# Softmax weights divided before their transpose, and value products written into transposed rows, in the mixers of the second block

**Trace summary.** The page is one execution under the profiler, slowest core; times in us unless marked ns, Lnnn a source line. Parts: engine busy times, 40 slices in busy tenths (PEclk is TensorE's granted clock), DMA queues, the critical chain, the costliest instruction groups (busy, mean ns, idle before and its releaser), DMA issues.

```text
span 1617.7 us, 27627 instructions
## 1 busy us (share of the span) xinstructions
PE 1578.3 (98%) x10342; PEld 1346.9 (83%) x10342; DVE 1219.2 (75%) x1499; ACT 1007.9 (62%) x1391; POOL 25.9 (2%) x37
## 2 busy tenths in 40 slices
PE   7999999999999999999999999999999999999998
PEld 6987888878878888899878888998788888888886
DVE  6677877765678777786775556867679898899887
ACT  5666656665566665843565545734567777777775
POOL 0000000000000000200000000200000000000000
PEclk9999999999999999999999999999999999999999
DMA  7534555445435555442255553631459999999994
GB/s 263 184 141 175 190 182 198 170 151 183 156 118 177 200 182 189 160 154 80 93 194 184 185 203 132 191 129 54 160 231 362 361 353 352 364 361 348 351 364 158
DMA packets 48526, 339.07 MB, mean 210 GB/s; under 512 B 5825, under 2 KB 6001, under 8 KB 8497
## 3 DMA queue, kind: packets, MB, share of 16 engines
q1 hardware_dynamic: 46368, 330.94, 55.3%
q0 software_dynamic: 2064, 6.83, 1.5%
HBM read 336.66 MB, written 1.10 MB: 209 GB/s over the span
## 4 chain that ended last, share of the span: by engine, by line
PE 51%; DVE 4%; ACT 3%; DMA 1%; issue 1%; POOL 0%; DVEq 0%; ACTq 0%; SPq 0%
PE PS L1690 16%; PE PS L1708 8%; PE PS L851 6%; PE PS L1795 5%; PE PS L1815 4%; PE PS L1796 3%; PE PS L1349 2%; PE PS L1649 1%; ACT MWH L2019 1%; DVE MWL L2809 1%; PE PS L1739 1%; DVE ARENA L3233 1%; PE PS L1673 1%; DMA ARENA<-rows_m 1%; PE PS L976 0%
## 5 line engine op out<-in xcount | busy, mean ns | idle before, releaser
L3450 DVE TENSOR_TENSOR EWL<-W,EWH 128x2048 fp32r<-128x2048 f32 x144 | 329.2, 2291 | 44.9 <-ACT EWH L2529 44.7
L1795 PE MATMUL PS<-HTB,WH 128*128 128x512 f32 x992 | 347.4, 394 | 1.6 <-DVE HTB L2782 1.6
L2529 ACT ACTIVATE EWH<-W 128x2048 fp32r<-128x2048 f32 x144 | 276.4, 1919 | 65.7 <-PE PS L1708 37.1
L1796 PE MATMUL PS<-HTB,WL 128*128 128x256 f32 x1056 | 295.8, 280 | 0.0
L2804 DVE TENSOR_TENSOR WL<-W,WH 128x2048 fp32r<-128x2048 f32 x99 | 226.5, 2288 | 36.5 <-ACT WH L2001 33.5
L851 PE MATMUL PS<-MWH,HTB 128*128 128x512 f32 (+1 forms) x960 | 250.6, 345 | 2.4 <-issue 1.5
L2001 ACT ACTIVATE WH<-W 128x2048 fp32r<-128x2048 f32 x99 | 189.6, 1919 | 98.0 <-PE PS L1796 88.7
L2809 DVE TENSOR_TENSOR MWL<-W,MWH 128x1024 fp32r<-128x1024 f32 x138 | 171.3, 1246 | 100.4 <-ACT MWH L2019 98.3
L2019 ACT ACTIVATE MWH<-W 128x1024 fp32r<-128x1024 f32 x138 | 144.7, 1055 | 143.2 <-PE PS L851 142.3
L1795 PEld LDWEIGHTS PS<-HTB,WH 128*128 128x128 f32 x992 | 186.2, 188 | 46.4 <-issue 2.2
L1796 PEld LDWEIGHTS PS<-HTB,WL 128*128 128x128 f32 x1056 | 198.6, 188 | 1.0
(11 more groups left out here) (376 smaller groups left out, 2412.3 us busy)
## 6 DMA issues: line engine op xcount, KB each, us to landing
W<-in_weights SPq DMA_DIRECT2D x312, 1024.0 KB, 4.8
ARENA<-rows_m POOLq DMA_DIRECT2D x8, 192.0 KB, 7.5
ARENA<-rows_m POOLq DMA_DIRECT2D x2, 768.0 KB, 10.0
CS<-in_consts POOLq DMA_DIRECT2D x3, 403.0 KB, 4.6
X<-in_x SPq DMA_DIRECT2D x2, 512.0 KB, 3.9
out<-X SPq DMA_DIRECT2D x4, 256.0 KB, 2.8
PR<-in_params SPq DMA_DIRECT2D x1, 830.0 KB, 10.3
CS<-in_consts POOLq DMA_DIRECT2D x2, 403.5 KB, 4.6
```

The lines of the kernel that those rows point to most:

```text
L1795: mm(PS[b][:, :], WH[:, sl, o:o + P], HTB[:, :, kk, :], start=(kk == 0), stop=False, skip_group_check=True)
L1796: ins = mm(PS[b][:, 0:256], WL[:, sl, o:o + P], HTH[:, kk, :], start=False, stop=(kk == KC - 1), skip_group_check=True)
L2529: A(EWH[tile % SPLIT][:, :], tile_ap(w0 + tile), ACT.Copy).then_inc(sem("moe_hi"), 1)
L3450: TT(EWL[tile % SPLIT][:, :], tile_ap(w0 + tile), EWH[tile % SPLIT][:, :].bitcast(F32), SUB).then_inc(sem("moe_lo"), 1)
```

**Old kernel.**

| what | value |
|---|---|
| median of 3 runs | 1619.18 us |
| span of the profiled execution | 1617.7 us |
| TensorE busy (matmul) | 1578.3 us (98%) |
| VectorE busy | 1219.2 us (75%) |
| ScalarE busy | 1007.9 us (62%) |
| DMA | 339.07 MB, mean 210 GB/s |
| share of TensorE in the chain that ended last | 51% |
| granted TensorE clock | 9 tenths or more in all 40 slices |

**Task.**

```python
def forgetting_attention(q, k, v, f, qnorm_g, knorm_g, f_bias):
    ...
    for i in range(T // FX_BLOCK):          # FX_BLOCK = 128, T = 256
        lo, hi = i * FX_BLOCK, (i + 1) * FX_BLOCK
        s = jnp.einsum('bhqd,bhkd->bhqk', q[:, :, lo:hi], k[:, :, :hi]).astype(F32) * scale
        s = s + c[:, :, lo:hi, None] - c[:, :, None, :hi]
        ...
        s = jnp.where(k_pos <= q_pos, s, -jnp.inf)
        p = jax.nn.softmax(s, axis=-1).astype(dt)
        outs.append(jnp.einsum('bhqk,bhkd->bhqd', p, v[:, :, :hi]))
    ...

def hybrid_mixer(h, ...):
    ...
    return jnp.concatenate([o_dn, o_fx, o_pl], axis=-1) @ w_out
```

**Patch.** The exponentials of a head are now multiplied by the inverse of their row sum on ScalarE before TensorE transposes them; VectorE inverts the sums head by head. The value product has its operands exchanged: the values are the stationary operand and the transposed weights the moving one, so that the result of a pair of heads stands in PSUM as 128 channels by 256 rows, and goes from there directly to `HTH` and `HTL`. The scaling into `HN` and the six transposes of these three chunks go away. The output projection takes its chunks in the order 6, 7, 3, 4, 5, 2, 0, 1.

```diff
-M2_OUT_CHUNKS = (6, 7, 4, 5, 3, 2, 0, 1)
+M2_OUT_CHUNKS = (6, 7, 3, 4, 5, 2, 0, 1)
...
-    M2_OT = [(4, 5), (3,), (0, 1), (2,)]
+    M2_OT = [(0, 1), (2,)]
...
 TensorE, fx_turn(g)
-                    pe.wait_ge(sem(m + "f_e"), h + 1)
+                    pe.wait_ge(sem("fx_divided"), FX_H * l + h + 1)
...
 TensorE, fx_values(g)
+                key = (m + "f", "o", g)
+                claim(pe, key)
                 for h in (2 * g, 2 * g + 1):
                     await_free_of(pe, (m + "f", "t", h))
-                    for n in range(NT):
-                        key = (m + "f", "o", n)
-                        if h == 0:
-                            claim(pe, key)
-                        for kt in range(n + 1):
-                            b = n + kt
-                            ins = mm(bank(key)[:, h * 64:(h + 1) * 64], m2.PT[:, h % 2, b * P:(b + 1) * P], m2.FV[:, kt, h * 64:(h + 1) * 64],
-                                     start=(kt == 0), stop=(kt == n))
-                        if h == FX_H - 1:
-                            done(ins, key)
+                for kt in range(NT):
+                    for r in range(2):
+                        h = 2 * g + r
+                        ins = mm(bank(key)[half[r], kt * P:256], m2.FV[:, kt, h * 64:(h + 1) * 64], m2.PT[:, r, kt * 256:256 + kt * P],
+                                 start=(kt == 0), stop=(kt == NT - 1), skip_group_check=True)
+                done(ins, key)
...
 TensorE, behind chunk_read(1)
-            for n in range(NT):
-                await_free_of(pe, (m + "f", "o", n))
-            for j in range(2):
-                transposed(m, j, M2_OT[j])
             await_free_of(pe, (m, "pz"))
             m2_chunk(6, first=True)
             m2_chunk(7)
+            for g in range(2):
+                await_free_of(pe, (m + "f", "o", g))
+                m2_chunk(3 + g)
             for t in range(NT):
                 await_free_of(pe, (m, "o", t))
-            for j in range(2, 4):
+            for j in range(len(M2_OT)):
                 transposed(m, j, M2_OT[j])
-            for j in range(2):
-                await_free_of(pe, (m, "oT", j))
-            m2_chunk(4)
+            await_free_of(pe, (m + "f", "o", 2))
             m2_chunk(5)
-            m2_chunk(3)
...
 ScalarE
+            def fx_divided(g):
+                for h in (2 * g, 2 * g + 1):
+                    act.wait_ge(sem("fx_ri"), FX_H * l + h + 1)
+                    for n, sl in enumerate((slice(0, P), slice(P, 384))):
+                        j = 2 * h + n
+                        ins = A(m2.EX[:, h % 2, sl], m2.EX[:, h % 2, sl], ACT.Copy, scale=st_ri[:, j:j + 1])
+                    ins.then_inc(sem("fx_divided"), 1)
+            def fx_out_hi(g):
+                key = (m + "f", "o", g)
+                await_full(act, key)
+                out_hi(A(HTH[:, 3 + g, :], bank(key)[:, 0:256], ACT.Copy))
...
             release(A(m2.PX.rearrange("p a b -> p (a b)"), bank(key)[:, :], ACT.Copy), key)
+            fx_divided(0)
             fx_turned(0)
...
             fx_exp(1)
+            fx_divided(1)
+            fx_out_hi(0)
             fx_turned(1)
             out_square(0)
             fx_exp(2)
+            fx_divided(2)
             out_root(0)
+            fx_out_hi(1)
             fx_turned(2)
             out_square(1)
             out_root(1)
-            for j in range(2):
-                m2_out_T(m, j)
+            fx_out_hi(2)
+            fd(27)
+            m2_out_T(m, 0)
             fd(28)
-            for j in range(2, 4):
-                m2_out_T(m, j)
+            m2_out_T(m, 1)
...
 VectorE
+            def fx_shares(g):
+                for h in (2 * g, 2 * g + 1):
+                    dve.wait_ge(sem(m + "f_e"), h + 1)
+                    dve.reciprocal(st_ri[:, 2 * h:2 * h + 2], st_sum[:, 2 * h:2 * h + 2]).then_inc(sem("fx_ri"), 1)
+            def fx_out_lo(g):
+                out_lo((m + "f", "o", g), 3 + g, 1)
...
+            fx_shares(0)
             state(0)
...
             state(1)
+            fx_shares(1)
...
+            fx_out_lo(0)
             fx_softmax(4)
             new_values(2)
             fx_softmax(5)
+            fx_shares(2)
             out_sums(0)
             state(2)
...
             gated(0)
+            fx_out_lo(1)
             new_values(3)
-            attn_out(m + "f", 6, 64, 384)
             out_sums(1)
             gated(1)
+            fx_out_lo(2)
```

More of the change, by code:

```diff
@@ L418, in plan_m2 @@
         pair("w")
-        for n in range(NT):
-            plan((m + "f", "o", n), 2 + n)
+        for g in range(2):
+            plan((m + "f", "o", g), 2 + g)
         for t in range(NT):
@@ L436, in plan_m2 @@
         rot((m, "vp", 3))
-        rot = Rot([6, 7])
-        for j in range(4):
+        rot((m + "f", "o", 2))
+        rot = Rot([7, 6])
+        for j in range(len(M2_OT)):
             rot((m, "oT", j))
@@ L1993, in hi @@
                 if prev_mixer[name] != "od":
-                    await_full(act, (prev_mixer[name], "oT", 3))
+                    await_full(act, (prev_mixer[name], "oT", 3 if prev_mixer[name] == "ev" else len(M2_OT) - 1))
                 elif j == 0:
@@ L3160, in decayed @@
                     await_free_of(dve, key)
-                    dve.sem_inc(sem(m + "_at"), 1)
                 for r in range(2):
@@ L3368, in mixer2 @@
             gated(0)
+            fx_out_lo(1)
             new_values(3)
-            attn_out(m + "f", 6, 64, 384)
             out_sums(1)
             gated(1)
-            for j in range(2):
+            fx_out_lo(2)
+            fd(27)
+            for j in range(len(M2_OT)):
                 out_lo((m, "oT", j), M2_OT[j][0], len(M2_OT[j]))
-            fd(28)
-            for j in range(2, 4):
-                out_lo((m, "oT", j), M2_OT[j][0], len(M2_OT[j]))
+                if j == 0:
+                    fd(28)
             fd(31)
```

**Outcome.** Change in run time: +1.1%.

The changed kernel takes 1637.08 us (median of four runs, 1636.33 to 1639.31) against 1619.03 us before in the same comparison: a ratio of 1.0113, with an interval of 1.0099 to 1.0127. It is 18.1 us slower, and above the top of the predicted range.

A forecast was written before the change was run, and what follows sets the result against it. TensorE was taken to bound the kernel almost everywhere; with its work cut by about 5.4 us, late turns still left a net loss of 4 us per mixer, 8 in all, taken as 7: 1626.0 us, range 1618.0 to 1631.0.

The forecast's parts named there:

- the output chunks behind the stretch are pure TensorE work and give nothing back: Output projection behind the small products: its chunks were taken to recover none of the 4 us per mixer lost before them.
- the late turns: Small products: transposes wait for inverse and scaled copies, about 1.8, 2.7 and 4 us late at the three pairs.
- VectorE's last correction of values: End of the small products: VectorE reaches it some 4.5 us late, and the last delta chunk waits for it.
- The price of the copies: ScalarE's scaled copies ahead of each turn: estimated at 0.7 us per head, 1.4 us per pair.
- as my steps lean to the late side: Reason given for taking 7 us of total loss instead of 8 us for two mixers.
- the unshaded sum: Loss over both mixers before shading: 4 us per mixer, 8 us in all.
- the saved TensorE work: Value products 0.65 us less per pair, 2 us per mixer, six transposes 0.7 us; about 5.4 us over two mixers.
- work taken from TensorE counts in full where new waits are shorter: Small products: TensorE's list has hardly a gap, so savings count fully if new waits are shorter than what is saved.
- the strongest way to the other side: ScalarE and VectorE deliver turns on time, waits hide behind delta-rule products, 5.4 us kept: 1613.8 us; faster by over 0.2%: 0.12.

**Why the prediction was wrong.**

The direction was right and the size was not: 1626 us was forecast, up to 1631, and 1637.1 us came.

The main cause of the 18.1 us is two separate delays of about the same size, of which only one was forecast: a weight half that ScalarE and VectorE split too late for the fifth output chunk (9.2 us, by the run that splits it earlier), and transposes of the attention's weights that wait for their division (8.5 us, by the run that leaves the division out). With the weight halves split before ScalarE and VectorE wait for the last transposes, the changed kernel takes 1627.9 us; with the division left out it takes 1628.6 us; with both edits it takes 1618.0 us, where the kernel before takes 1619.0 us.

**The step that failed** is the sentence that the output chunks behind the stretch are pure TensorE work and give nothing back. It put the output chunks at nothing, and they cost 9.2 us. The chunks' weights are split by ScalarE and VectorE into three buffers, half by half. Before, the half of the fifth chunk stood in these two lists ahead of the wait for the transposes of the delta rule's rows, which TensorE made behind the second chunk. The change makes these transposes behind the fourth chunk, and puts the half behind the wait for the first of them. ScalarE then stood 7.48 us at that wait; with the halves split early it started on this half 2.72 us behind the one before, and here 9.03 us behind it. TensorE waited 2.76 us for the half in each mixer. The time from the first output chunk to the end of the projection grew from 24.04 to 28.70 us in the first mixer and from 22.61 to 25.64 in the second, 7.7 us together; with the halves split earlier it was 24.05 and 22.64 us. The Trainium skill, page "PSUM — Partial Sum Buffer", section "Engine vs sequencer instructions", calls the queues of ScalarE and VectorE "strict FIFO"; by that rule, the trace agrees: no split passed the waiting copy in those 7.48 us. The diff shows `fd(28)`, which splits this half, behind the first group of transposes both before and after; but TensorE made that group ahead of all chunks before, and makes it behind four of them after. The prediction never set the two lists side by side.

**Right: the late turns.** The forecast took 4 us per mixer for a chain of turns made late by inverse and scaled copies, and then shaded it to 3.5. The stretch of small products, from the pooling products to the first output chunk, grew by 4.26 and 4.83 us. In the first mixer TensorE waited 1.42, 1.08 and 2.36 us at the three turns (a turn is the transposes of one pair of heads). Counted from the pooling products they start 1.5, 2.4 and 4.5 us later than before, where 1.8, 2.7 and 4 were forecast, and VectorE's last correction of values comes 4.4 us later, where 4.5 were. (The pooling products start at 767.38 after and 767.99 before, the correction at 789.93 and 786.10.) The second and third turn of before:

```profile
777.11 0.83 PE L1406 MATMUL PS<-CS,ARENA 128*128 128x128 f32 x6
...
782.15 0.55 PE L1406 MATMUL PS<-CS,ARENA 128*128 128x128 f32 x3
```

The price of the copies was right too: four took 1.49 us, 1.4 were estimated. With the division put alone into the kernel before, the time was 1632.2 us, 13.6 us over before, so the delay needs no help from the exchanged products. Shading the sum "as my steps lean to the late side" had no row behind it: the changed kernel with its weights split earlier, which has this delay alone, is 8.7 us over before, against the 8 us of the unshaded sum.

**Right in price, wrong in value: the saved TensorE work.** A pair's value product fell by 0.68 us (1.55 to 0.87), 0.65 were forecast, and the six transposes went. (The 0.65 do not follow from the forecast's own terms: 1.55 less 0.8 is 0.75.) But the forecast held that work taken from TensorE counts in full where new waits are shorter. Without the division and without the stall, 2.7 us less work per mixer shortened the stretch of small products by 0.68 and 0.23 us, and the kernel came out the same as before (ratio 0.9994, 0.9983 to 1.0006). The scores, softmax and exponentials on one side and VectorE's list with the states of the delta rule on the other run about as long as TensorE's list: in the first mixer two waits of 1.2 and 1.1 us appeared, where there had been one of 0.41. So the strongest way to the other side that the forecast named, 1613.8 us, did not come about even with the division left out. Where the division is in, the kernel with the saved work comes out further ahead: the changed kernel with its halves split early is 8.7 us over before, the kernel before with the division alone 13.6 us. In the profiled executions that difference lies mostly in one stretch of the second mixer, where the latter ran with the granted clock between 0.50 and 0.65 for some 10 us; why it did is open. On the price itself, the Trainium skill, page "TensorEngine Tiling (Array Packing)", section "When to Use Tiling", advises to swap stationary and streaming operand and to tile by columns where the moving side has only 64 columns; the records agree (12 in 1.55 us, 8 in 0.87 us).

**The clock is a companion of the late turns, not their cause.** Behind the third turn the granted clock fell to 0.65 over 4 us in the first mixer, and to 0.57 with the weight halves split early. With that kernel's waits filled by transposes of a constant it stayed at 1.00, and the kernel took 1627.6 us against 1627.9: at full clock TensorE reached the last delta chunk earlier and waited 1.10 us for VectorE there. Elsewhere low clock does cost: the first mixer's output projection lost 4.66 us, the second's 3.03, with the same wait of 2.76 us; in the first the clock behind it was 0.59, in the second it stayed at 1.00. Some 0.9 us of the difference between the profiled executions lie outside the two mixers' measured parts and were not followed up.

**What to carry to other kernels.**

When one engine's list is reordered, put the lists of the engines that feed it beside it and count, for each wait, what stands behind it that was urgent: making the transposes two chunks later held up, unseen, the weights of a later chunk as well. A step put between the exponentials and their transpose lengthens every link of a chain of heads, so it costs time even on an engine with slack (ScalarE was busy for 62% of the span). And an engine that is 98% busy over the kernel can still be level with two other chains in one stretch; work taken from it there turns into waits. A run that leaves the feared cost out altogether (here the division) shows how much of the saving is left.

**What was not expected of the hardware.**

The granted clock fell behind waits as short as 1.2 us: in the changed kernel with the weight halves split early and no division, six of the second mixer's delta products behind such a wait took 1.42 us (L1503) instead of 0.84 us in the first, behind the same wait. Where it fell differed from mixer to mixer for the same waits: in the changed kernel it fell behind the third turn in the first mixer (a wait of 2.36 us) and stayed at 1.00 there in the second (2.35 us). In the kernel before with the division alone it was low for some 10 us in the second mixer (0.65, 0.50 and 0.57 in three windows of 4 us), although TensorE's records fill nearly all of them, and not at all in the first, behind a wait of the same length (1.58 us). The stretch of small products is 3.3 us longer in that second mixer than in the first.
